# One gather of 96 columns in place of one of 64 and one of 32, at the end of each expert round

## The edit

The picks of the light tokens and of the extras now lie side by side in one tile of 64 + 32 columns. The gathers for a next round become one of 96 columns, four chunks of channels to a bank (banks 2 and 3), and the heavy gather, which is unchanged. ScalarE empties the 96 columns in four copies, two for the light tokens and two for the extras, after the first gather; its copy of the extras behind the heavy gather is gone. The first gather of all stays at 64 columns, now over two banks and with two copies.

```diff
-        PMH, PMX, PML = at(11776, TT, P), at(12032, TT, EXTRA), at(16640, TT, NARROW)
+        PMH, PMLX = at(11776, TT, P), at(20480, TT, NARROW + EXTRA)
+        PML, PMX = PMLX[:, :, 0:NARROW], PMLX[:, :, NARROW:NARROW + EXTRA]
...
-            def gather_light():
+            def small_bank(i, n):
+
+                return PS[2 + i][:, 0:4 * n].rearrange("p (k n) -> p k n", k=4)
+
+            def gather_small(n):
 
                 for k in range(KD):
                     for t in range(TT):
-                        mm = pe.matmul(bank(2, KD)[:, k, :], H[:, t, P * k:P * k + P], PML[:, t, :], start=t == 0, stop=t == TT - 1)
+                        mm = pe.matmul(small_bank(k // 4, n)[:, k % 4, :], H[:, t, P * k:P * k + P], PMLX[:, t, 0:n], start=t == 0, stop=t == TT - 1)
                 mm.then_inc(sem("light_gathered"), 1)
 
             def gather_heavy():
 
-                for k in range(KD):
-                    for t in range(TT):
-                        mm = pe.matmul(PS[3][:, 32 * k:32 * k + 32], H[:, t, P * k:P * k + P], PMX[:, t, :], start=t == 0, stop=t == TT - 1)
                 for k in range(KD):
                     for t in range(TT):
                         mm = pe.matmul(bank(k // 4, 4)[:, k % 4, :], H[:, t, P * k:P * k + P], PMH[:, t, :], start=t == 0, stop=t == TT - 1)
...
-            gather_light()
+            gather_small(NARROW)
...
-                        gather_light()
+                        gather_small(NARROW + EXTRA)
                         gather_heavy()
...
-            def tokens_light(r):
+            def tokens_first():
+
+                act.wait_ge(sem("light_gathered"), 1)
+                for i in range(2):
+                    ins = act.activation(XGF[:, 4 * i:4 * i + 4, :], PS[2 + i][:, 0:SEQ].rearrange("p (k n) -> p k n", k=4), ACT.Copy)
+                ins.then_inc(sem("light_x"), 1)
+
+            def tokens_small(r):
 
                 act.wait_ge(sem("light_gathered"), r + 1)
-                act.activation(XGF, bank(2, KD), ACT.Copy).then_inc(sem("light_x"), 1)
+                for i in range(2):
+                    small = PS[2 + i][:, 0:4 * (NARROW + EXTRA)].rearrange("p (k n) -> p k n", k=4)
+                    act.activation(XGF[:, 4 * i:4 * i + 4, :], small[:, :, 0:NARROW], ACT.Copy)
+                    ins = act.activation(XGX[:, 4 * i:4 * i + 4, :], small[:, :, NARROW:NARROW + EXTRA], ACT.Copy)
+                ins.then_inc(sem("light_x"), 1)
 
             def tokens_heavy(r):
 
                 act.wait_ge(sem("heavy_gathered"), r + 1)
-                act.activation(XGX, PS[3][:, 0:SEQ].rearrange("p (k n) -> p k n", k=KD), ACT.Copy)
                 for i in range(2):
                     ins = act.activation(XGH[:, 4 * i:4 * i + 4, :], bank(i, 4), ACT.Copy)
                 ins.then_inc(sem("xg_high"), 1)
```

More of the change, by code:

```diff
@@ L1009, in tokens_heavy @@
                 ins.then_inc(sem("xg_high"), 1)
-            tokens_light(0)
+            tokens_first()
             def narrow(g):
@@ L1028, in narrow @@
                         act.activation(MHTN[(s - 1) % 2][:, m, :], bank(7, 4)[:, m, :], ACT.Copy).then_inc(sem("hid_turned"), chunks)
-                tokens_light(g + 1)
+                tokens_small(g + 1)
                 tokens_heavy(g)
@@ L1054, in mid @@
                         silu(c)
-                tokens_light(r + 1)
+                tokens_small(r + 1)
                 tokens_heavy(r)
```

## What the kernel has to compute

```python
def moe_swiglu(h, w_router, b_router, w1, w3, w2):
    logits = (h @ w_router).astype(jnp.float32) + b_router.astype(jnp.float32)
    top_val, top_idx = lax.top_k(logits, TOP_K)
    top_w = jax.nn.softmax(top_val, axis=-1)
    gate = jnp.einsum('blk,blke->ble', top_w,
                      jax.nn.one_hot(top_idx, N_EXPERTS, dtype=jnp.float32)).astype(h.dtype)
    out = jnp.zeros_like(h)
    for e in range(N_EXPERTS):
        out = out + gate[..., e:e + 1] * swiglu(h, w1[e], w3[e], w2[e])
    return out
```

## Where the time went without the edit

| what | value |
|---|---|
| median of 3 runs | 2500.13 us |
| the profiled execution, its own time | 2496.05 us |
| its span in the profile | 2494.2 us |
| TensorE matmul busy | 2320.4 us (93%), 17769 instructions |
| TensorE weight load busy | 1647.6 us (66%) |
| VectorE, ScalarE busy | 1135.9 us (46%), 743.0 us (30%) |
| chain that ended last | TensorE 72%, DMA 16%, VectorE 7% |
| DMA `ring<-in_moe_w` in that chain | 14% |
| gather of the light tokens, L672 | 192 instructions in 6 gathers, median 275 ns |

### Its profile

The page is one execution under the profiler, slowest core; times in us unless marked ns, Lnnn a source line. Parts: engine busy times, 40 slices in busy tenths (PEclk is TensorE's granted clock), DMA queues, the critical chain, the costliest instruction groups (busy, mean ns, idle before and its releaser), DMA issues.

```text
span 2494.2 us, 42295 instructions
## 1 busy us (share of the span) xinstructions
PE 2320.4 (93%) x17769; PEld 1647.6 (66%) x17769; DVE 1135.9 (46%) x1860; ACT 743.0 (30%) x1132; POOL 217.5 (9%) x247
## 2 busy tenths in 40 slices
PE   6998999999789899999999999989989998898998
PEld 2774759974334255447766776678668987555996
DVE  3405635542610111004554455465356668994673
ACT  2100535431100000003443344344345542103552
POOL 0400410001000000000000000000000035650000
PEclk9999999999899999999999999989999999999999
DMA  7826347557799999999999799945648555704552
GB/s 291 196 85 252 77 162 232 188 192 306 279 394 371 412 365 395 394 400 332 394 394 397 258 394 394 379 135 186 210 179 274 185 190 161 284 5 155 181 185 79
DMA packets 268075, 644.89 MB, mean 259 GB/s; under 512 B 12559, under 2 KB 102832, under 8 KB 249144
## 3 DMA queue, kind: packets, MB, share of 16 engines
q1 hardware_dynamic: 261720, 627.86, 68.8%
q0 software_dynamic: 5584, 12.28, 2.5%
q10 hardware_dynamic: 592, 2.15, 0.2%
HBM read 641.18 MB, written 1.05 MB: 257 GB/s over the span
## 4 chain that ended last, share of the span: by engine, by line
PE 72%; DMA 16%; DVE 7%; issue 2%; ACT 1%; SPq 1%; POOL 1%; DVEq 0%; POOLq 0%; ACTq 0%
DMA ring<-in_moe_w 14%; PE bank L1789 7%; PE bank L1806 5%; PE bank L1807 5%; PE bank L1808 5%; PE bank L1816 4%; PE bank L1818 4%; PE bank L1817 4%; PE bank L791 3%; PE bank L903 2%; PE bank L1850 2%; PE bank L2243 2%; PE bank L904 2%; PE bank L905 2%; PE bank L710 2%
## 5 line engine op out<-in xcount | busy, mean ns | idle before, releaser
L1327 DVE TENSOR_TENSOR w_low<-ring,w_high 128x1024 fp32r<-128x1024 f32 x168 | 198.5, 1220 | 186.3 <-ACT w_high L1067 186.3
L2721 DVE TENSOR_TENSOR ring_low<-ring,up_high 128x1024 fp32r<-128x1024 f32 x186 | 226.6, 1275 | 114.9 <-ACT up_high L2360 114.7
L1806 PE MATMUL bank<-ht_low,up_high 128*128 128x256 f32 x960 | 270.9, 282 | 0.0
L1067 ACT ACTIVATE w_high<-ring 128x1024 fp32r<-128x1024 f32 x168 | 169.9, 1054 | 244.3 <-DMA ring<-in_moe_w 206.8
L2360 ACT ACTIVATE up_high<-ring 128x1024 fp32r<-128x1024 f32 x186 | 182.6, 1046 | 85.5 <-PE bank L1818 73.5
L1806 PEld LDWEIGHTS bank<-ht_low,up_high 128*128 128x128 f32 x960 | 180.2, 188 | 1.6 <-issue 0.8
L1807 PE MATMUL bank<-ht_high_cf_up,up_high 128*128 128x256 f32 x640 | 180.1, 281 | 0.0
L1808 PE MATMUL bank<-ht_high_cf_up,ring_low 128*128 128x256 f32 x640 | 178.0, 278 | 0.0
L1789 PE MATMUL bank<-HT,ring 128*128 128x256 f32 x704 | 159.0, 388 | 6.8 <-ACT HT L2335 4.7
L1789 PEld LDWEIGHTS bank<-HT,ring 128*128 128x128 f32 x704 | 136.9, 195 | 29.3 <-ACT HT L2335 7.3
L791 PE MATMUL bank<-ring,arena 128*32 128x128 f32 x4480 | 143.1, 278 | 3.9 <-issue 3.9
(11 more groups left out here) (478 smaller groups left out, 4140.7 us busy)
## 6 DMA issues: line engine op xcount, KB each, us to landing
ring<-in_moe_w SPq DMA_DIRECT2D x336, 1024.0 KB, 13.1
ring<-in_w_ada SPq DMA_DIRECT2D x48, 1024.0 KB, 7.4
ring<-in_ada_w SPq DMA_DIRECT2D x48, 1024.0 KB, 5.1
ring<-in_ffn_w_up SPq DMA_DIRECT2D x44, 1024.0 KB, 5.1
ring<-in_ffn_w SPq DMA_DIRECT2D x33, 1024.0 KB, 5.4
ring<-in_ret_w_in SPq DMA_DIRECT2D x24, 1024.0 KB, 5.2
ring<-in_ffn_w_down SPq DMA_DIRECT2D x22, 1024.0 KB, 4.9
ring<-in_w_in SPq DMA_DIRECT2D x12, 1024.0 KB, 9.5
```

The lines of the kernel that those rows point to most:

```text
L1067: act.activation(WH[half % SPLIT][:, :], slot(moe_first + i)[:, HALF * (q % 2):HALF * (q % 2) + HALF], ACT.Copy)\
L1327: dve.tensor_tensor(out=WL[half % SPLIT][:, :], in0=slot(i)[:, HALF * (q % 2):HALF * (q % 2) + HALF], in1=WH[half % SPLIT][:, :], op=ALU.s ...
L1806: pe.matmul(o, high, HT_LOW[:, k, :], start=k == 0, stop=False)
L2721: dve.tensor_tensor(out=low_of(base + tile, q), in0=slot(base + tile)[:, HALF * q:HALF * q + HALF], in1=high_of(part, n), op=ALU.subtract) ...
```

## A guess before measuring

It took the weights' DMA as the bound inside rounds and TensorE at their ends; 2 x 4 us at narrow ends plus 3 x 3.55 us elsewhere made 18.7, taken as 18, giving 2482 us (range 2475 to 2493).

## On the chip

Change in run time: -1.2%.

The kernel became faster: 2469.64 us median (2468.08 to 2471.21, 4 runs) against 2499.49 us for the kernel before (2498.17 to 2501.82, 4 runs), a ratio of 0.988 with a 95% interval of 0.9862 to 0.9897. The profiled executions differ by 27.9 us (spans 2494.2 and 2466.3 us), and these are taken apart here.

The account below looks back on a forecast made before the run.

Parts of the forecast that it names:

- TensorE, not the weights' DMA, is the bound at the ends of rounds: At round ends: TensorE's gather frees no ring slot, so DMA runs dry; TensorE time removed brings the next round's loads forward.
- A gather costs its weight loads and not its columns: In the gathers: one of 96 columns should cost about 3.6 us, as the 64 do now.
- The extras' gather goes, 20.8 us in all: At five round ends: 5.00 and 5.17 us removed at narrow ends, 3.55 us at the mid and each wide end.
- The clock as a danger: Low clock moved onto `w2` tiles behind two narrow gathers: up to 13.9 us lost each, about 2509 us; slower 0.04.
- Four of five microseconds at a narrow end: At each narrow end: of about 5 us removed, 4 come back, as DMA lost about 3.5 us behind the gather.
- a little more: At narrow ends: DMA time lost during the gather itself, beyond about 3.5 us behind it; no size given.
- The mid and wide ends give their TensorE time in full, 3.55 us each: Mid and first wide end have no TensorE slack; the last wide end has no expert work behind it; 3.55 us each.
- the sum had 18.7: Over five round ends: expected gain of 2 x 4 + 3 x 3.55 = 18.7 us, taken as 18.

## Review

### Why the prediction was too small

**The main cause.** The kernel went from 2499.49 to 2469.64 us, where 2482 us (2475 to 2493) were predicted. The change took 27.6 us out of the gathers at the five round ends (63.95 to 36.32 us). Of these, 17.8 us are the removed pass of 32 columns at full clock, 5 x 3.55. The other 9.9 us are TensorE's clock, which fell in that pass or right behind it at four of the five ends and no longer does. With the pass put back alone, into the new places and with the new copies, the kernel took 2500.26 us beside 2500.51 us of the kernel before; with the pass left out of the kernel before, the stretch from the first gather to the last took 831.65 us, as with the change (832.25), against 857.2 us before. Three passes in a row, of 96, 128 and 128 columns, ran at full clock at all five ends, so it is not their number that brought the clock down.

**TensorE, not the weights' DMA, is the bound at the ends of rounds: right.** Of the 27.6 us taken from the gathers 25 us were still gained at the end of the last one, and the DMA share behind the first narrow, the mid and the first wide gather rose from 0.78 to 1.02, from 0.68 to 0.86 and from 0.05 to 0.35.

**A gather costs its weight loads and not its columns: right.** 96 columns take 3.55 us where 64 took 3.52, and 128 take 3.60 us. In the Trainium skill ("TensorE: Matmul & The Clock Gate", LDWEIGHTS (loading the stationary operand)) the time of a weight load goes by the columns of the stationary tile; those are 128 in all of these passes, and the trace agrees.

**The extras' gather goes, 20.8 us in all: the step that failed.** The sum counted the removed pass, with what the low clock had added to it at the narrow ends, and took the heavy gather of 128 columns behind it as unchanged. It was unchanged in work only: at four ends it went from 5.28 to 5.46 us to 3.60 us, 6.9 us that the sum lacked. The rows to see it were there: the same gather at 3.65 us at the mid end and 5.46 us at the narrow end, and a clock of 0.67 beside it. The prediction used the clock only as a way to lose.

**The clock as a danger: it went the other way.** The fear was that a shorter gather would move a low clock onto the `w2` tiles behind. They took 13.91 us at 1.00 both times. Only in the kernel before with the pass moved between those tiles did the low clock land on them, and there 32 instructions took 8.74 instead of 7.04 us. After the change the clock did fall elsewhere, in the round behind the mid end, as told below; with the pass left out of the kernel before it stayed up in that round, so that the shorter gathers need not bring this about.

**Four of five microseconds at a narrow end: too little by 1.1 and 1.5.** The gathers lost 6.83 us at each, and the rounds behind them took 1.76 and 1.36 us more, so 5.1 and 5.5 us were kept. The bound was the DMA time lost in the 14 us behind the gather, 3.5 us, and "a little more" for the gather itself. That little was mis-sized: the DMA share of 0.86 in the 14 us of the gather was worth another 14 x (1.03 - 0.86) = 2.4 us. Behind the shorter gather the share is 1.02, so what is left over in the narrow rounds is bound by the weights again.

**The mid and wide ends give their TensorE time in full, 3.55 us each: not at the mid end, and too little at the wide ones.** The round behind the mid gather took 1.9 us more, so 1.7 of its 3.6 us were kept. In this execution the clock fell twice in that round, to 0.57 and 0.50 behind waits of about 2 us for the split weights, and TensorE was busy 2.8 us longer there. With the pass left out of the kernel before the round ran at full clock and took 226.11 us, 0.4 more than the 225.69 before, so 3.1 of the 3.6 us were kept there; whether the change has a part in those falls is not shown. The first wide gather lost 5.2 us and the round behind it was another 2.3 us shorter. Most of those 2.3 us lie in its first tiles, which ran at half clock after an idle stretch for about 6 us before and about 3 us after; that fall is in both kernels, and whether the change shortened it was not tried. The last wide gather gave its 5.2 us whole. At the five ends together 25 us were kept, where the sum had 18.7.

**The remainder.** 0.7 us ahead of the first changed gather and 2.2 us behind the last make up the rest of the 27.9 us between the profiled executions. The time behind the last gather was 863.8 to 866.3 us in the six kernels' profiles, so this is not put down to the change.

### What to carry to other kernels

Passes over the same stationary tiles that are bound by weight loads should be joined where their columns can lie side by side: the added columns were free here within 0.03 us, and each joined pass took 3.55 us at least off TensorE. Before a step is called unchanged, look at the granted clock within it and at the same step elsewhere in the trace; if its durations differ, as 3.65 and 5.3 us did here, a neighbour may own the difference, which leaving the neighbour out can show. And where an engine blocks the ring that feeds it, bound the gain by the DMA share over the whole blocked stretch, not only behind it.

### What the hardware showed

TensorE's clock fell while the engine was busy without a gap: in the kernel before, matmuls and weight loads filled 5.00 of 5.00 us of the pass of 32 columns that followed the one of 64, at a mean clock of 0.69. Counted over one profile of each kernel, it fell in this pass or right behind it at 4 of 5 round ends of the kernel before, 3 of 5 with the two passes restored, and 2 of 5 with the pass standing alone between `w2` tiles; in the gathers of the 15 ends without such a pass (the change, the pass left out, 128 columns in its place) it never did. Why one end is struck and the next is not stays open: the mid end was spared in the kernel before and struck with the passes restored. In the pass behind a first gather only 32 and 128 columns were tried.

The two levels, 2.4 and 1.2 GHz, are seen best where the pass stood alone: 3.5 us at 0.51 behind it, then 1.00, and the tiles there took 1.7 us longer. In the gathers the means of 0.58 to 0.81 mix the two, and a pass so struck took 4.2 to 6.2 instead of 3.6 us. The Trainium skill ("TensorE: Matmul & The Clock Gate", Part 1: The HAM clock gate) lists two states of this clock gate, full and half rate; the trace agrees, with 1.00 and 0.51.
